# Hybrid attention layer on eight cores: sparse heads multiplied in pairs, a third bank for late projections, a scale on ScalarE, first reads and the layer norm's end in halves

## The chip, the cores and the metric

One Trainium2 chip, all eight cores, one launch. Each core owns 128 of the 1024 tokens and runs the same program on its own data. The metric is the device time of the slowest core in microseconds (us), and lower is better. TensorE (PE) multiplies into PSUM, VectorE (DVE), ScalarE (ACT) and GpSimd (POOL) work element by element, SyncE (SP) issues most transfers. They are in-order queues coupled by semaphores only.

## The reference, cut to what matters

```python
proj = x @ w_in + b_in          # qa,ka,va,ga: 8 heads of 128; qb: 8 heads; kb,vb: one head; gb; qi,ki,wi
ya = chunk_relpos_attention(qa, ka, va, rel_bias)         # group A: 9-chunk band, bias per head
qb, kb, qi, ki = rope(...)
yb = indexed_sparse_attention(qb, kb, vb, qi, ki, wi, topk)   # group B: 256 keys a query, shared key and value
y = concat([ya * silu(ga), yb * silu(gb)]) @ w_out
ple = sigmoid(x @ w_pg + b_pg) * (p @ w_ple)
return layer_norm(ALPHA * x + y + ple, ln_g, ln_b)        # d_model 2048, 1024 tokens
```

The selection of keys is done with a mask on the scores (32 rounds of the eight largest), so a sparse head multiplies all 1024 keys.

## The kernel before, in words

**Precision by splitting.** Every fp32 product is three products of fp32r parts (`product3`, L639): high by high, low by high, high by low. ACT casts the high part of each operand and DVE subtracts it to get the low part. For heads, the two parts of the turned probabilities lie side by side, so one 256-column matmul (L808) multiplies the value's high part with both, and a 128-column one (L809) the value's low part with the high probabilities.

**Weights in slabs.** Weights come in slabs of 128x1024 fp32 (512 KB) through a ring: SP issues the transfer (L552), ACT splits off the high part (`split_hi`, L828), DVE (or POOL, L603, for the K and V blocks) the low part (`split_lo`, L977), PE multiplies. Four split slots, and each side works three slabs ahead (`lead`). The ring has 5 raw slots (`RAW`). From the block QB1 on, when the transposed input `x_hi`/`x_lo` (memory `x_home`) is dead, 6 more lie in it (`SPARE`), and the first transfers into these wait for the last product of V7, the block ahead of QB1.

**The order** is one list, `SCHEDULE`, written by `make_schedule` and walked by every engine: slab steps ("mm") of the blocks K0, V0, QI0, ..., K7, V7, then the late part QB1, GB1, PG1, PLE1, PG2, PLE2, PG3, PLE3, OA0 to OA3, OB0 to OB3 (75 slabs). Stages of the heads hang at given steps. A dense head (0 to 7) hangs on its V block. A sparse head (8 to 15) starts every 45/7 steps after V7 (`B_PERIOD`), with the offsets of `B_STAGES`: scores, least, exp, norm (a reciprocal of the row sum), two turns (transposes of the probabilities, at `B_TURNS` 6 and 8), scale (gate row times inverse sum, DVE L1098), pv (PE: a transpose of the gate row L805 and then L808/L809), pv_sum (ACT copies one half L938, DVE adds the other L1103 and multiplies by the gate L1105), y_hi (ACT L952), y_lo (DVE L1244).

**PSUM.** Eight banks: 0 to 3 a ring for projections, 4 and 5 scores, 6 turns, 7 pv. In the late part the ring is banks 0 and 1, bank 2 takes every other pv, bank 3 every other turn. Three stretches matter below.

- *The first stage* multiplies the input by the first 328 columns of weights (kb, vb, ki, wi) in all eight banks, 16 steps of 8 token tiles, three matmuls each. Then `first_evac` (DVE L1011) reads the banks in two halves of three instructions, `ki_rope` turns ki, and K0 starts when the first half has been read.
- *V7 to QB1*: QB1 takes bank 0, which V7 has just used, so it waits for `v_evac` (DVE L1215, L1216). QB1's rows are then read by DVE (L1056) into `block_row`, rotated by POOL (`rotate_own`, L515 to L520), and only behind this in POOL's queue comes the load of the next bias row (L571, 256 KB) for GB1, which DVE needs to read GB1's bank (again L1056).
- *The end*: after each OB block DVE adds its bank to `row` (L1048) and takes statistics (L1051). The layer norm then runs three column blocks on DVE (L1253, L1265) and the fourth on ACT and POOL (L958, L618, L620).

## Time and profile before

| what | value |
|---|---|
| time, median of 3 runs | 591.66 us (590.08 to 592.92) |
| the profiled execution's own time | 592.91 us |
| its span, slowest core (3) | 591.1 us |
| spans of the eight cores | 586.2 to 591.1 us |
| busy share on core 3: PE, DVE, ACT, POOL | 94%, 72%, 47%, 19% |

The profiled execution took 1.8 us more than its span, and 1.25 us more than the median of the runs. Busy time of PE is modelled, since matmuls overlap; what counts is where it idles, and at which clock it was allowed to run.

### The profile page before, as it was taken

Reading aid. Unit: us, or ns where it says so; the run is one execution under the profiler, and the core shown is the slowest. Engines: PE = TensorE matmul, PEld = TensorE weight load, DVE = VectorE, ACT = ScalarE, POOL = GpSimd, SP = SyncE. Lnnn points to the kernel's source line nnn. Section 1 sums busy time; section 2 is a strip of 40 time slices with the busy share of each in tenths; the row PEclk is TensorE's granted clock in tenths of the full one; section 3 lists DMA queues with packets and bytes.
Section 4 is the critical chain, followed back from the end, with each engine's and each line's share of the span. In section 5 each row is a group of like instructions: output and inputs, shape, how many; then the busy total and the mean of one; then the engine's idle time right before and its main releaser. Section 6 shows DMA issues by size and latency. Waiting matters only on the chain.

```text
span 591.1 us, 8513 instructions; the slowest of 8 cores (586.2 to 591.1 us)
## 1 busy us (share of the span) xinstructions
PE 557.5 (94%) x3292; PEld 509.2 (86%) x3292; DVE 423.3 (72%) x620; ACT 277.3 (47%) x393; POOL 111.5 (19%) x82
## 2 busy tenths in 40 slices
PE   5989899988999999999999999999989999999991
PEld 5989899766899989989989989989978778888881
DVE  3685463796434777775877677777359899999996
ACT  4554322676432244244154154152256667677770
POOL 2000620002433007007007007009103200100002
PEclk9999999999999999999999999999989999999997
DMA  8858794898521328339238338246259998999911
GB/s 193 223 147 255 224 178 155 229 297 250 148 66 43 99 75 283 96 103 276 76 122 264 106 121 281 72 124 214 63 147 317 296 363 275 282 315 328 309 75 71
DMA packets 32440, 111.74 MB, mean 189 GB/s; under 512 B 3872, under 2 KB 6064, under 8 KB 32016
## 3 DMA queue, kind: packets, MB, share of 16 engines
q1 hardware_dynamic: 30096, 102.32, 56.6%
q0 software_dynamic: 2304, 8.88, 5.9%
q8 instruction: 26, 0.43, 0.3%
q14 instruction: 14, 0.11, 0.1%
HBM read 110.13 MB, written 1.05 MB: 188 GB/s over the span
## 4 chain that ended last, share of the span: by engine, by line
PE 69%; DVE 14%; DMA 7%; issue 4%; ACT 3%; POOL 1%; SPq 0%; DVEq 0%; ACTq 0%
PE banks L642 62%; DVE slab_lo L977 6%; PE banks L731 3%; DMA raw<-in_w_slabs 3%; DMA raw<-in_x_t 3%; PE banks L808 2%; DMA bias_row<-in_b_rows 2%; ACT slab_hi L828 1%; DVE prob_t L983 1%; PE banks L809 1%; DVE banks L1084 1%; ACT prob_t L834 1%; DVE y_prob L1215 1%; DVE x_lo L977 1%; PE banks L772 1%
## 5 line engine op out<-in xcount | busy, mean ns | idle before, releaser
L828 ACT CAST slab_hi<-raw 128x1024 fp32r<-128x1024 f32 (+2 forms) x163 | 151.9, 944 | 90.4 <-PE banks L642 50.7
L977 DVE TENSOR_TENSOR slab_lo<-raw,slab_hi 128x1024 fp32r<-128x1024 f32 (+2 forms) x131 | 136.5, 1059 | 31.4 <-ACT slab_hi L828 20.0
L642 PE MATMUL banks<-slab_hi,x_hi 128*128 128x512 f32 (+2 forms) x352 | 136.6, 388 | 5.6 <-DVE slab_lo L977 2.9
L642 PE MATMUL banks<-slab_hi,x_lo 128*128 128x512 f32 (+2 forms) x352 | 132.4, 376 | 0.0
L642 PE MATMUL banks<-slab_lo,x_hi 128*128 128x512 f32 (+2 forms) x352 | 132.1, 375 | 0.0
L603 POOL TENSOR_TENSOR slab_lo<-raw,slab_hi 128x1024 fp32r<-128x1024 f32 x32 | 77.5, 2445 | 254.6 <-ACT slab_hi L828 254.6
L642 PE MATMUL banks<-x_hi,slab_hi 128*128 128x384 f32 (+1 forms) x512 | 121.4, 313 | 1.8 <-DVE masks_band L1011 1.8
L642 PE MATMUL banks<-x_hi,slab_lo 128*128 128x384 f32 (+1 forms) x512 | 119.8, 310 | 0.0
L642 PE MATMUL banks<-x_lo,slab_hi 128*128 128x384 f32 (+1 forms) x512 | 119.8, 310 | 0.0
L642 PEld LDWEIGHTS banks<-x_hi,slab_hi 128*128 128x128 f32 x512 | 80.4, 189 | 2.6 <-issue 2.0
L642 PEld LDWEIGHTS banks<-slab_hi,x_hi 128*128 128x128 f32 x352 | 67.0, 190 | 17.7 <-DVE slab_lo L977 5.0
L642 PEld LDWEIGHTS banks<-x_lo,slab_hi 128*128 128x128 f32 x512 | 79.8, 189 | 0.0
L642 PEld LDWEIGHTS banks<-x_hi,slab_lo 128*128 128x128 f32 x512 | 79.8, 189 | 0.0
L642 PEld LDWEIGHTS banks<-slab_hi,x_lo 128*128 128x128 f32 x352 | 67.0, 190 | 11.5
L642 PEld LDWEIGHTS banks<-slab_lo,x_hi 128*128 128x128 f32 x352 | 67.2, 191 | 9.3
L977 DVE TENSOR_TENSOR slab_lo<-x_home,slab_hi 128x1024 fp32r<-128x1024 f32 x40 | 48.3, 1219 | 5.5 <-ACT slab_hi L828 5.2
L834 ACT CAST prob_t<-banks 128x512 fp32r<-128x512 f32 (+1 forms) x34 | 17.4, 512 | 69.0 <-PE banks L731 69.0
L828 ACT CAST slab_hi<-x_home 128x1024 fp32r<-128x1024 f32 x40 | 41.6, 1050 | 11.0 <-PE banks L642 11.0
L983 DVE TENSOR_TENSOR prob_t<-banks,prob_t 128x512 fp32r<-128x512 f32 (+1 forms) x34 | 20.1, 592 | 29.7 <-ACT prob_t L834 29.6
L1162 DVE MAX8 best<-score 128x8 f32<-128x1024 f32 x32 | 39.2, 1224 | 1.9 <-DVE block_row L1056 0.2
L1157 DVE MATCH_REPLACE8 score<-best,score 128x1024 f32<-128x1024 f32 x32 | 38.7, 1209 | 0.0
L919 ACT ACTIVATE y_prob<-banks,low 128x640 f32<-128x640 f32 (+1 forms) x16 | 15.3, 957 | 34.2 <-DVE low L1084 34.2
(179 smaller groups left out, 576.9 us busy)
## 6 DMA issues: line engine op xcount, KB each, us to landing
raw<-in_w_slabs SPq DMA_DIRECT2D x132, 512.0 KB, 5.7
x_home<-in_w_slabs SPq DMA_DIRECT2D x40, 512.0 KB, 9.3
raw<-in_x_t SPq DMA_DIRECT2D x15, 512.0 KB, 5.5
bias_row<-in_b_rows POOLq DMA_DIRECT2D x13, 256.0 KB, 6.2
raw<-in_w_first SPq DMA_DIRECT2D x16, 164.0 KB, 4.7
row<-in_x_own POOLq DMA_DIRECT2D x1, 1024.0 KB, 16.4
toeplitz<-in_toep POOLq DMA_DIRECT2D x8, 128.0 KB, 5.1
kv_b<-in_ln_g POOLq DMA_DIRECT2D x1, 1024.0 KB, 11.7
```

Source lines behind the costliest of these rows:

```text
L603: nc.gpsimd.tensor_tensor(l, raw_of(done)[:, at], f(h), ALU.subtract).then_inc(pool_lo_ok, 1)
L642: last = nc.tensor.matmul(o, ll if p == 2 else lh, rl if p == 1 else rh, start=first and p == 0 and opens, stop=final and p == 2 and closes)
L731: last = nc.tensor.transpose(o, t, i)
L772: nc.tensor.matmul(s_ps[:, at], qi[odd][:, t, :], ki_hi[:, at], start=True, stop=False)
L808: nc.tensor.matmul(two(pv_ps[:, 0:2 * P]), vh, pt[:, i, :, :], start=i == 0, stop=False)
L828: last = nc.scalar.copy(h, raw_of(n)[:, at])
L834: last = nc.scalar.copy(dst, src)
L919: nc.scalar.activation(prob_of(h)[:, 0:tiles_of(h) * P], s_ps[:, score_cols(h)], ACT.Exp, bias=low[:], scale=-1.0, accum_out=total[:]).the ...
L977: last = nc.vector.tensor_tensor(l, raw_of(n)[:, at], f(h), ALU.subtract)
L983: last = nc.vector.tensor_tensor(dst, src, f(h), ALU.subtract)
L1157: nc.vector.match_replace(out=score[:], in_to_replace=best[:], in_values=score[:], imm_value=TAKEN).then_inc(picked, 1)
L1162: nc.vector.max(best[:], score[:]).then_inc(picked, 1)
```

## The change

**Sparse heads in pairs.** The probabilities of heads 2p and 2p+1 are turned into one buffer (`pair_pt`), four parts side by side. `pair_pv` multiplies a pair with 8 matmuls of 512 columns and 8 of 256, in bank 7 alone. The gate rows of a pair are transposed in a turn bank (`pair_gate`, which now is a turn stage), and sum, gate product and split run once for a pair on 256 columns. The buffer lies in the dead `x_hi`/`x_lo`, where two spare slab slots were. Those two lie in the dead `prob_t` now and can be used once head 7's pv is done, so the late ring has 9 slots (5 and 4, `X_SLOTS`) in its first two rounds and 11 after that. **Three banks** (0 to 2) serve the late projections, and QB1 begins in bank 1, which K7 used. **The scale** by the inverse sum runs on ACT, its factor 0.5 goes into DVE's gate product; for dense heads it hangs one step later. **First reads in halves**: DVE reads banks 0 to 3 as soon as token tile 3 of the last step is done (`first_half`), `ki_rope` does its rotation ahead of two small copies, and ki's first turn hangs one step later. **The tail**: each OB block is added and counted in two halves of 256 columns, OB3's half blocks go to two banks and the first half ends three half slabs before the second; all of the layer norm runs on DVE, and the last column block is finished and stored in halves. `freq` lies in `row` now, so the load of `row` waits for the angle tables.

```diff
+X_SLOTS = 4
...
-    _m = (_n - LATE_SLAB) % (RAW + SPARE)
+    _m = _n - LATE_SLAB
+    if _m >= RAW + X_SLOTS:
+        _m = (_m - RAW - X_SLOTS) % (RAW + SPARE)
...
-LATE_RING, PV_BANK_2, TURN_BANK_2 = 2, 2, 3
+LATE_RING, TURN_BANK_2 = 3, 3
...
-        EARLY_READ, _ring = dict(_last), 0
+        EARLY_READ, _ring = dict(_last), 1
...
-B_STAGES = {"scores": 0, "least": 1, "exp": 2, "norm": 3, "scale": 8, "pv": 10, "pv_sum": 11, "y_hi": 13, "y_lo": 14}
+B_STAGES = {"scores": 0, "least": 1, "exp": 2, "norm": 3, "scale": 8}
...
+PAIR_STAGES = {"pair_pv": 10, "pair_sum": 11, "pair_gate": 11, "pair_hi": 13, "pair_lo": 14}
...
-    stages += [(k0 + 2, ("ki_turn", 0)), (k0 + 4, ("ki_turn", 1)), (k0 + 5, ("kb_rope",)), (k0 + 7, ("masks",))]
+    stages += [(k0 + 3, ("ki_turn", 0)), (k0 + 4, ("ki_turn", 1)), (k0 + 5, ("kb_rope",)), (k0 + 7, ("masks",))]
...
-                stages.append((end[b], ("evac", b)))
+                stages.append((end[b] + (b == "OB2"), ("evac", b)))
...
-    freq = sb("freq", [P, FREQS])
+    freq = row[:, 0:FREQS]
...
+    row_pieces = [slice(j * COL, (j + 1) * COL) for j in range(3)] + [slice(3 * COL, 3 * COL + HALF), slice(3 * COL + HALF, D_MODEL)]
...
+        at = B_AT["slabs"] + X_SLOTS // 2 * SLAB
+        return (x_hi, x_lo)[r][:, at:at + 2 * SLAB].rearrange("p (t c q) -> p t c q", t=4, c=4)
...
-                if n >= LATE_SLAB + RAW + SPARE:
+                rounds = LATE_SLAB + 2 * (RAW + X_SLOTS)
+                if n >= rounds + SPARE - X_SLOTS:
                     wait_lo(sp, n - RAW - SPARE)
+                elif n >= rounds:
+                    sp.wait_ge(pv_ok, H_A)
+                elif n >= LATE_SLAB + RAW + X_SLOTS:
+                    wait_lo(sp, n - RAW - X_SLOTS)
...
+                pool.wait_ge(arg_ok, len(TABLE_AT))
...
+                    if k == KT - 1 and t == KEY_TILES // 2 - 1:
+                        last.then_inc(first_half, 1)
...
+                if b == "OB3":
+                    if start:
+                        pe.wait_ge(exp_ok, H_A + H_B)
+                    parts = {3: [(3, 0), (2, 1), (3, 1)], 2: [(2, 0)]}.get(s, [(s, 0), (s, 1)])
+                    for slab, half in parts:
+                        wh, wl = slab_parts(FIRST_SLAB[b] + slab)
+                        for i in range(2):
+                            at = slice(i * COL + half * HALF, i * COL + (half + 1) * HALF)
+                            to = (banks_[0], bank[SCORE_BANK])[half][:, 0:HALF]
+                            last = product3([(to, *y_parts(H_A + 2 * slab + i), wh[:, at], wl[:, at], True, True)],
+                                            (slab, i) == (0, 0), (slab, i) == (3, 1))
+                        if (slab, half) == (3, 0):
+                            last.then_inc(last_half, 1)
+                    last.then_inc(proj_done if s == 3 else slab_used, 1)
...
+                    last.then_inc(pv_ok, 1)
+                elif what == "pair_gate":
+                    p = step[1]
+                    pe.wait_ge(scaled, H_A + 2 * p + 2)
+                    turn_tiles(step, [(t_tiles[:, i, :], gate_rows[:, bass.ts(2 * p + i, P)], ident[:]) for i in range(2)])
+                elif what == "pair_pv":
+                    p = step[1]
+                    h = H_A + 2 * p + 1
+                    pe.wait_ge(turn_read, turn_no("turn", h, 1) + 1)
+                    pe.wait_ge(b_lo, b_parts.index("v") + 1)
+                    pe.wait_ge(y_ok, H_A + p)
+                    for i in range(KEY_TILES):
+                        vh, vl = value_parts(h, i)
+                        probs = pair_pt(i // 4)[:, i % 4]
+                        nc.tensor.matmul(pv_ps.rearrange("p (c q) -> p c q", c=4), vh, probs, start=i == 0, stop=False)
+                        last = nc.tensor.matmul(pair_ps[:, :, 0:P], vl, probs[:, 0:4:2, :], start=False, stop=i == KEY_TILES - 1)
...
+                elif what == "scale":
+                    h = step[1]
+                    act.wait_ge(norm_ok, h + 1)
+                    act.wait_ge(gated, GATES.index(g_block(h)) + 1)
+                    at = bass.ts(h % H_A, P)
+                    nc.scalar.activation(gate_rows[:, at], gate_rows[:, at], ACT.Copy, scale=inv[:]).then_inc(scaled, 1)
...
-                    if h:
+                    if h == 0:
+                        act.wait_ge(dots_ok, H_IDX)
+                    elif h < H_A:
...
+                        act.wait_ge(proj_done, DONE_AT["V7"])
+                        if h >= H_A + 2:
+                            act.wait_ge(pv_ok, H_A + (h - H_A) // 2)
+                    turned_hi(step, [(prob_t(h, r, 0), t_tiles[:, 0:len(turned_tiles(h, r)), :])])
...
+                elif what == "pair_sum":
+                    p = step[1]
...
+                        act.wait_ge(yb_lo, p)
+                    nc.scalar.copy(two(pv_sum[:]), pair_ps[:, :, P:2 * P]).then_inc(half_ok, 1)
...
+                elif what == "pair_hi":
+                    p = step[1]
+                    act.wait_ge(y_ok, H_A + p + 1)
+                    nc.scalar.copy(pair_y(p)[0], pv_sum[:]).then_inc(yb_hi, 1)
...
-                    act.wait_ge(root_in, 2)
-                    at = slice(LN_VECTOR * COL, D_MODEL)
-                    nc.scalar.activation(row[:, at], row[:, at], ACT.Identity, bias=dev[:, 3:4], scale=dev[:, 2:3]).then_inc(unit_ok, 1)
...
-                dve.wait_ge(slab_used, FIRST_ITEMS)
...
+                    if half:
+                        dve.wait_ge(slab_used, FIRST_ITEMS)
+                    else:
+                        dve.wait_ge(first_half, 1)
...
+                    if what == "OB":
+                        for half in range(2):
+                            to = slice(at.start + half * HALF, at.start + (half + 1) * HALF)
+                            if b == "OB3" and half == 0:
+                                dve.wait_ge(last_half, 1)
+                            else:
+                                dve.wait_ge(proj_done, a)
+                            part = bank[SCORE_BANK][:, 0:HALF] if b == "OB3" and half else src[:, bass.ts(half, HALF)]
+                            ch.link(nc.vector.tensor_tensor(row[:, to], part, row[:, to], ALU.add))
+                            stat = nc.vector.bn_stats(stats[:, 2 * number(b) + half, :], row[:, to])
+                            if half:
...
-                nc.vector.tensor_scalar(gate_rows[:, at], gate_rows[:, at], inv[:], 0.5, ALU.mult, ALU.mult).then_inc(scaled, 1)
...
+                ch.link(nc.vector.tensor_tensor(pv_sum[:, 0:P], pv_ps[:, 0:P], pv_sum[:, 0:P], ALU.add))
+                nc.vector.scalar_tensor_tensor(y_f[:, bass.ts(h, P)], pv_ps[:, 2 * P:3 * P], 0.5, pv_sum[:, 0:P], ALU.mult, ALU.mult).then_inc(y_ok, 1)
...
+            def pair_product(step, t_ps):
+                p = step[1]
+                dve.wait_ge(half_ok, H_A + p + 1)
+                ch.link(nc.vector.tensor_tensor(two(pv_sum[:]), pair_ps[:, :, 0:P], two(pv_sum[:]), ALU.add))
+                dve.wait_ge(turn_hi, TURNS.index(step) + 1)
+                nc.vector.scalar_tensor_tensor(pv_sum[:], t_ps[:, 0:2 * P], 0.5, pv_sum[:], ALU.mult, ALU.mult).then_inc(y_ok, 1)
+                dve.wait_ge(y_ok, H_A + p + 1)
+                dve.sem_inc(turn_read, 1)
...
+                elif what == "pair_lo":
+                    p = step[1]
...
-                    for j in range(LN_VECTOR):
-                        if j:
-                            centred(j)
+                    for at in row_pieces:
+                        if at.start and at.start % COL == 0:
+                            centred(at.start // COL)
                         ch.wait()
-                        at = bass.ts(j, COL)
```

The order of three places, as built. First, PE in the late part: one sparse head's pv before (`prob_t` is the turned probabilities, `x_hi`/`x_lo` hold the shared value), the first four of its sixteen products,

```order
L805 MATMUL banks<-ident,gate_rows 128x128
L808 MATMUL banks<-prob_t,x_hi 128x256
L809 MATMUL banks<-prob_t,x_lo 128x128
L808 MATMUL banks<-prob_t,x_hi 128x256
L809 MATMUL banks<-prob_t,x_lo 128x128
```

and a pair's, after the change, its last two products, the next slab and the pair's gate transposes:

```order
L854 MATMUL banks<-x_lo,x_hi 128x512
L855 MATMUL banks<-x_lo 128x2x128
L663 MATMUL banks<-slab_hi,x_hi 128x512
L663 MATMUL banks<-slab_lo,x_hi 128x512
L663 MATMUL banks<-slab_hi,x_lo 128x512
L663 MATMUL banks<-slab_hi,x_hi 128x512
L663 MATMUL banks<-slab_lo,x_hi 128x512
L663 MATMUL banks<-slab_hi,x_lo 128x512
L769 MATMUL banks<-ident,gate_rows 128x128 x2
```

There are 16 products for two heads instead of 32, and the transposes of the gates stand one slab behind them instead of ahead. Second, DVE where GB1's bank is read (`block_row<-banks,bias_row`), before,

```order
L1103 TENSOR_TENSOR pv_sum<-banks,pv_sum 128x128
L1105 TENSOR_TENSOR pv_sum<-banks,pv_sum 128x128
L977 TENSOR_TENSOR slab_lo<-x_home,slab_hi 128x1024
L983 TENSOR_TENSOR x_lo<-banks,x_hi 128x512
L983 TENSOR_TENSOR prob_t<-banks,prob_t 128x4x128
L977 TENSOR_TENSOR slab_lo<-x_home,slab_hi 128x1024
L1056 TENSOR_TENSOR block_row<-banks,bias_row 128x512
L1084 ISA banks,low<-banks,score 128x1024
L1084 ISA low 128x1
L977 TENSOR_TENSOR slab_lo<-x_home,slab_hi 128x1024
L1244 TENSOR_TENSOR x_lo<-pv_sum,x_hi 128x128
L1098 TENSOR_SCALAR gate_rows<-gate_rows,inv 128x128
```

and after:

```order
L1036 TENSOR_TENSOR slab_lo<-x_home,slab_hi 128x1024 x3
L1042 TENSOR_TENSOR x_lo<-banks,x_hi 128x512
L1042 TENSOR_TENSOR x_hi<-banks,x_hi 128x4x128
L1036 TENSOR_TENSOR slab_lo<-x_home,slab_hi 128x1024
L1130 TENSOR_TENSOR block_row<-banks,bias_row 128x512
L1158 ISA banks,low<-banks,score 128x1024
L1158 ISA low 128x1
L1036 TENSOR_TENSOR slab_lo<-x_home,slab_hi 128x1024
L1042 TENSOR_TENSOR x_lo<-banks,x_lo 128x4x128
```

Head 8's sum, product, split and scale are gone from this stretch. The read of GB1 has kept its place, one slab behind the first turn of head 9, and head 9's second turn stands behind it. Third, DVE at the end of the program, from OB3's second half on, after the change:

```order
L1117 TENSOR_TENSOR row<-banks,row 128x256
L1118 BN_STATS stats<-row 128x6
L1320 BN_AGGR mean_var<-stats 128x2
L1321 TENSOR_SCALAR dev<-mean_var 128x1
L1326 SCALAR_TENSOR_TENSOR row<-row,mean_var,kv_b 128x512
L1331 RECIPROCAL dev<-dev 128x1
L1336 SCALAR_TENSOR_TENSOR row<-row,dev,masks_band 128x512
L1326 SCALAR_TENSOR_TENSOR row<-row,mean_var,kv_b 128x512
L1336 SCALAR_TENSOR_TENSOR row<-row,dev,masks_band 128x512
```

Before, add and statistics had 512 columns there, three blocks were normalised on DVE; now two more blocks of such pairs follow, the last with its second instruction in two halves (`128x256 x2`).

## Rows read from the trace of the kernel before

**Rows 1.** All cores: span and mean granted TensorE clock

```profile
core 3: 591.1 us, clock 0.988
...
core 7: 588.4 us, clock 0.993
```

**Rows 2.** Waits of PE over the span, core 3: in total, times, longest

```profile
PE banks L642 <- DVE y_prob L1216: 2.1, 1, 2.1
...
PE banks L642 <- DVE masks_band L1011: 1.8, 1, 1.8
...
PE banks L805 <- DVE prob_t L983: 1.5, 2, 0.8
```

**Rows 3.** Busy time by stretch: PE, PEld, DVE, ACT, POOL, then granted clock, DMA share, GB/s

```profile
71.00:74.00 3.00, 3.00 (x12) 3.00 (x13) 2.96 (x6) 0.00 (x0) 3.00 (x3) 0.54 0.76 191
...
436.00:440.00 4.00, 4.00 (x15) 3.17 (x14) 1.44 (x2) 1.32 (x2) 0.00 (x0) 0.57 0.99 313
440.00:460.00 20.00, 20.00 (x99) 16.61 (x98) 18.59 (x22) 14.72 (x19) 6.51 (x5) 1.00 0.98 308
...
500.00:560.00 60.00, 59.90 (x320) 50.33 (x320) 55.95 (x81) 43.18 (x60) 1.59 (x3) 1.00 0.96 304
```

**Rows 4.** The first stage's end in PE's and DVE's timelines: start, duration

```profile
67.23 0.31 PE L642 MATMUL banks<-slab_hi,x_hi 128*128 128x320 f32 x1
...
68.85 0.31 PE L642 MATMUL banks<-slab_hi,x_lo 128*128 128x328 f32 x1
...
69.20 1.29 DVE L1011 TENSOR_TENSOR kv_b<-banks,block_row 128x512 f32<-128x512 f32 x2 [7.53 <-PE banks L642]
70.41 0.41 DVE L1011 TENSOR_TENSOR masks_band<-banks,block_row 128x256 f32<-128x256 f32 x1
```

**Rows 5.** The chain that ended last, within 433 to 478 us: start, duration, piece

```profile
435.56 2.17 PE banks L642 x6
...
452.57 0.69 DVE block_row L1056
...
453.34 1.64 POOL block_row L515
...
461.40 9.81 DMA bias_row<-in_b_rows
...
475.31 0.33 PE banks L805
```

**Rows 6.** Waits of ACT on core 7, 434 to 456 us

```profile
ACT slab_hi L828 <- DMA x_home<-in_w_slabs: 0.5, 1, 0.5
```

**Rows 7.** The page's transfers: issuer, count, KB each, median us to landing

```profile
x_home<-in_w_slabs SPq DMA_DIRECT2D x40, 512.0 KB, 9.3
...
bias_row<-in_b_rows POOLq DMA_DIRECT2D x13, 256.0 KB, 6.2
```

**Rows 8.** PE's timeline around head 14's pv

```profile
540.58 0.39 PE L642 MATMUL banks<-slab_hi,x_lo 128*128 128x512 f32 x1
540.81 0.27 PE L805 MATMUL banks<-ident,gate_rows 128*128 128x128 f32 x1
...
542.71 0.45 PE L642 MATMUL banks<-slab_hi,x_hi 128*128 128x512 f32 x1
```

**Rows 9.** Groups by line and shape, 437 to 591 us: count, busy us, mean ns

```profile
L1048 DVE TENSOR_TENSOR row<-banks,row 128x512 f32<-128x512 f32 x8 | 5.5, 686 | 2.1 <-PE banks L642 2.1
...
L1103 DVE TENSOR_TENSOR pv_sum<-banks,pv_sum 128x128 f32<-128x128 f32 x9 | 2.5, 282 | 0.0
```

**Rows 10.** DVE in the timeline of the program's end

```profile
579.41 0.69 DVE L1048 TENSOR_TENSOR row<-banks,row 128x512 f32<-128x512 f32 x1 [1.82 <-PE banks L642]
...
582.16 0.74 DVE L1265 SCALAR_TENSOR_TENSOR row<-row,dev,masks_band 128x512 f32<-128x512 f32 x1
...
583.60 1.63 DVE L1265 SCALAR_TENSOR_TENSOR row<-row,dev,masks_band 128x512 f32<-128x512 f32 x1
...
586.93 0.75 DVE L1265 SCALAR_TENSOR_TENSOR row<-row,dev,masks_band 128x512 f32<-128x512 f32 x1
```

More of the change, by code:

```diff
@@ L170, in make_schedule @@
             first, late = (k1 + 4, 0) if n == 0 else (start[b] + 1, 1)
-            stages += [(first, ("scores", n)), (first + 1, ("least", n)), (first + 2, ("exp", n)), (first + 3, ("norm", n)), (first + 3, ("scale", n)),
+            stages += [(first, ("scores", n)), (first + 1, ("least", n)), (first + 2, ("exp", n)), (first + 3, ("norm", n)), (first + 4, ("scale", n)),
                        (first + 4 + late, ("turn", n, 0)), (first + 5 + late, ("turn", n, 1))]
@@ L197, in make_schedule @@
         sooner = 1 if i == H_B - 1 else 0
-        stages += [(at + n - sooner * (what in ("y_hi", "y_lo")), (what, H_A + i)) for what, n in B_STAGES.items()]
+        stages += [(at + n, (what, H_A + i)) for what, n in B_STAGES.items()]
+        if i % 2:
+            stages += [(at + n - sooner * (n > 11), (what, i // 2)) for what, n in PAIR_STAGES.items()]
         stages += [(at + n, ("turn", H_A + i, r)) for r, n in enumerate(B_TURNS)]
-    assert at + B_STAGES["pv"] <= end["OA3"]
+    assert at + PAIR_STAGES["pair_pv"] <= end["OA3"]
     for n, stage in sorted(stages, key=lambda s: s[0]):
@@ L219 @@
 GATES = [s[1] for s in ORDER_OF["gate"]]
-assert HEADS == list(range(H_A + H_B)) == [s[1] for s in ORDER_OF["pv"]]
+assert HEADS == list(range(H_A + H_B)) and [s[1] for s in ORDER_OF["pv"]] == list(range(H_A))
 def turn_no(*stage):
@@ L357, in build_program @@
     as_tiles = lambda t_ps: t_ps.rearrange("p (t q) -> p t q", q=P)
-    late_pv = lambda h: h > H_A and h % 2 == 1
-    pv_of = lambda h: bank[PV_BANK_2 if late_pv(h) else PV_BANK]
+    pv_ps = bank[PV_BANK]
+    pair_ps = pv_ps.rearrange("p (a c) -> p a c", a=2)
     first_ps = lambda half, a, b: banks[:, 4 * half:4 * half + 4, a:b]
@@ L414, in raw_of @@
             return raw[:, slot, :]
-        at = (slot - RAW) % 2 * X_COLS + B_AT["slabs"] + (slot - RAW) // 2 * SLAB
+        i = slot - RAW
+        at = i % 2 * X_COLS + B_AT["slabs"] + i // 2 * SLAB if i < X_SLOTS else 2 * X_COLS + (i - X_SLOTS) * SLAB
         return x_home[:, at:at + SLAB]
@@ L555, in _ @@
                 slab(n)
-            for j in range(D_MODEL // COL):
-                if j < LN_VECTOR:
-                    sp.wait_ge(row_out, j + 1)
-                else:
-                    sp.wait_ge(row_last, 1)
-                sp.dma_start(out_dram[:, bass.ts(j, COL)], row[:, bass.ts(j, COL)]).then_inc(out_done, 16)
-            sp.wait_ge(out_done, 16 * D_MODEL // COL)
+            for j, at in enumerate(row_pieces):
+                sp.wait_ge(row_out, j + 1)
+                sp.dma_start(out_dram[:, at], row[:, at]).then_inc(out_done, 16)
+            sp.wait_ge(out_done, 16 * len(row_pieces))
         @block.gpsimd
@@ L1246, in _ @@
                     ch.wait()
+                    dve.wait_ge(bank_read, DONE_AT["OB3"])
                     ch.link(nc.vector.bn_aggr(mean_var[:], stats[:]))
```

108 lines of the change are left out of this document (43 added, 65 removed).

## The prediction

> **What bounds the kernel now.** I read the spans of the cores first. The slowest core, 3, sets the time, and the eight lie within 1% [rows 1], so a term counts as far as the slow cores all get it. Then PE's waits: two single waits of some 2 us each, one ahead of K0 (for DVE's L1011, first reads) and one ahead of QB1 (for L1216, V7's reads), and 1.5 us at two sparse heads' pv [rows 2]. Between these PE runs without a gap, so the kernel is bound by PE's work, and a saving counts where it takes PE's work or its waits away. Third, the stretches: right behind both waits the granted clock is 0.54 and 0.57, that is mostly the lower level of 1.2 GHz after a full 2.4 ahead, and from 440 on it is back at 1.00 [rows 3]. Each wait is thus paid twice. In the late part DVE is busy 18.6 of 20 us and later 56 of 60 [rows 3], a second engine near its bound, which matters for what PE may gain there. Last the chain: between QB1 and head 9's pv it leaves PE altogether. DVE reads QB1 at 452.57, POOL rotates from 453.34 to 461.40, behind it the bias row for GB1 is loaded for 9.81 us, and DVE's stall on it leads to the pv at 475.31 [rows 5].
>
> **First reads in halves.** DVE's first half takes from 69.20 to 70.82, 1.62 us. The last twelve products, those of token tiles 4 to 7, begin at 67.23 and the last at 68.85 [rows 4]. Started 0.35 us behind tile 3's last one, as the read now is behind tile 7's, the half is done at about 69.05, when PE ends. The wait of 1.8 us [rows 2] goes, and with it the low clock: 0.46 x 3 us = 1.4 us in the first stretch and a little after it, 1.6 us. Gain on core 3: 3.4 us. Core 7 has hardly lost clock (0.993 in the mean [rows 1]) and gets the wait alone, some 1.9. ki's rotation comes 1.6 us earlier in DVE's queue and its turn one step later, so it isn't what is late next. The load of `row` waits for tables that are done long before; nothing. Bounds: 1.8 to 3.5.
>
> **QB1 in bank 1.** The wait of 2.1 us and 0.43 x 4 = 1.7 us of clock [rows 2, 3] make 3.8 at most. But V7's own rows must still be read and turned: head 7's v turn hangs one slab into QB1, and DVE's reads end where QB1 began before, at 435.5 [rows 5], so about 0.6 us comes back there, and DVE's queue in the next 15 us is nearly full [rows 3]. What moves ahead is DVE's chain to QB1's read, by about 2.3 us on core 3. The slabs for QB1's end can't be asked for before V7 ends. On core 7 ACT already waits for one of them [rows 6], so it gains next to nothing, I take 0.3. Range 0 to 3.8.
>
> **Pairs.** A head's gate transpose and pv take from 540.81 to 542.71, 1.90 us, and a 512-column product takes 540.81 - 540.58 = 0.23 [rows 8]. The sixteen products alternate 256 and 128 columns, 1.9/16 = 0.118 each. A 256-column product costs at least the 0.118 and at most the 0.147 of one of 320 columns (1.62/11 [rows 4]); I take 0.118, the nearer in columns. A pair costs 8 x 0.23 + 8 x 0.118 = 2.8, and two transposes, each 0.27 alone [rows 8] but overlapping, 0.3: 3.1 instead of 3.8. Gain 0.7 a pair, 2.8 for four. DVE: three 128-column instructions a head at 0.28 become three of 256 a pair; between 0.282 and 0.686 for 512 [rows 9] that is 0.42, so 1.7 becomes 1.3 a pair, and the scale, as short as these, 0.3 a head, moves to ACT. Some 4 us of DVE's late work go and keep pace with PE. ACT takes eight scales more and fewer, longer copies, and has room [rows 3]. For dense heads the scale stands on ACT ahead of its first turn, where it waits for DVE's reciprocal. That stands in DVE's queue where it stood, ahead of PE's turn, and PE's list shows no wait there that DVE's relief could shorten much, so nothing either way; if each of the eight cost its own 0.3 us it would be 2.4, which goes into rival 2.
>
> Now the place that speaks against it. Head 8's pv used to lie between QB1 and GB1. Without it PE reaches GB1's end 1.9 us sooner, while the bias row still comes 452.57 to 471.21, 18.6 us after QB1's read starts. DVE's queue then stands at GB1's read, with head 9's second turn behind it, and the pair's pv waits for that turn. From QB1's read to the pv it was 475.31 - 452.57 = 22.7 us; less 0.4 for the scale and split that stood there, 22.3. So up to that pv the change gains 0.4 and not 1.9, and the pv itself then costs 2.8 instead of 1.9: 0.4 - 0.9 = -0.5. In this the two old waits of 1.5 us [rows 2] have turned into one of about 3: 1.5 and head 8's 1.9, less 0.4. The other three pairs give 0.7 each, 2.2. Pairs in total: 1.7 on core 3, the same on core 7 within 0.3. A PE wait of 3 us may cost clock again, up to 1.7 as behind the other two, hidden in part since DVE is late too: 0.5. Net 1.2. Bounds: 0 (clock in full) and 2.8 + 1.5 = 4.3 (the bias in time).
> The Trainium skill (DMA: Bandwidth & Descriptors, Queues, rings and completion order) has each DMA engine take turns between its queues packet by packet. By that the bias row, on a queue of its own, wouldn't wait behind the slabs; the 9.81 us measured beside the slabs under way disagrees.
>
> **Nine ring slots** instead of 11 in two rounds, and three banks: no wait of PE's for a transfer exists in the late part [rows 2], and at 308 GB/s [rows 3] a slab takes 512 KB/308 = 1.7 us, so nine slots cover 15 us against 9.3 from issue to landing [rows 7]. Nothing. The third bank takes away no wait but QB1's.
>
> **The end.** OB3 in 256-column pieces: 48 x 0.118 = 5.7 us for 24 x 0.23 = 5.5, +0.2 (7.1 and +1.6 by the 320-column ones). The halved add and statistics cost DVE 4 x 0.42 for 2 x 0.69, +0.3 a block, and DVE feeds PE there without slack: +0.3. Behind PE's end: from 579.41 to the end of 586.93 + 0.75 = 587.68 it is 8.3 us [rows 10]. After: 0.9 for half an add and half the statistics, 1.3 to the first L1265 (582.16 - 579.41 less 1.4), then three pairs of instructions at 583.60 - 582.16 = 1.44, then two halves, 0.9. That is 7.4, for the instructions of 1.63 us that ran beside POOL's are gone: -0.9. The last transfer goes out alone and not behind another, -0.4. Net -0.8.
> By the Trainium skill (TensorE: Matmul & The Clock Gate, Back-to-back issue gap) a 256-column product at 2.4 GHz takes 0.109 us, an estimate of 5.2 us for OB3 in place of my 5.7; with it the end gains 0.5 more.
>
> **Sum.** Core 3: 3.4 + 2.3 + 1.2 + 0.8 = 7.7, 591.1 - 7.7 = 583.4. Core 7: 1.9 + 0.3 + 1.2 + 0.8 = 4.2, 588.4 - 4.2 = 584.2, now the slowest. The profiled execution took 592.91, 1.8 above its span, so 586.0 for such an execution; the median of the runs lies 1.25 lower, 584.7. I say **584.5 us**.
>
> **Rivals.**
> 1. *The bias row comes in time* (chance 0.2): nine slots mean a shorter queue, and its usual landing is 6.2 us [rows 7], 3.6 less than in the chain. Then most of the wait of 3 us goes, 2.6, and the 0.5 of clock: 3.1 more, 581.4. Against it: DMA is busy 98% there [rows 3]. The rule of the Trainium skill above speaks for it.
> 2. *Most of it stays hidden* (0.1): only PE's first wait goes, without clock (1.9), the transfers behind V7 eat QB1's gain on all cores, the new wait takes 3 us and 1.7 of clock, pairs give 0: 591.66 - 1.9 = 589.8, about no change. Also here: other stalls between 104 and 150 us swallow the first gain, or the changed copies don't overlap as written.
> 3. *Slower: the short ring starves PE* (0.04). Place: QB1 to PG1, the 18 slabs of two rounds. A slot's round is landing plus split and wait; x_home's 9.3 is a median, and if a round took 9 x 1.7 = 15.3 us plus 0.5 us for each slab, PE would lose 0.5 x 18 = 9 us, more than the 7.2 of all gains: 584.5 + 9 = 593.5. It decides from 0.4 us a slab on. Against it: landing and split together took less with 11 slots, and the queue shortens with the slots.
>
> **Numbers.** Forecast case 0.66, rivals 0.2, 0.1, 0.04. The range reaches from rival 1 with QB1's gain in full on core 7 too, cut at 579.5, to just short of rival 2 (589.0). What a measurement can tell from no change is 0.5%, 588.7. Faster: the forecast but for 0.01, rival 1 and 0.02 of rival 2's spread, 0.87. Same: the rest of rival 2, that 0.01 and 0.01 of rival 3, 0.1. Slower 0.03.
>
> **What would show it.** PE without a wait at K0 and at QB1, the clock at 1.00 there; DVE's L1130 for GB1 waiting 2 to 4 us for the bias row, and PE's pair pv behind it about 3 us; pair pv 2.8 us; DVE without any 1.6 us instruction at the end. The forecast falls if the clock drops elsewhere on every core, if ACT waits for slabs behind V7 for more than 1 us each, or if no bias wait shows.

## The result, and the profile after

The changed kernel takes 587.31 us, median of 7 runs (584.85 to 588.72), the kernel before 591.66 (590.08 to 592.98) measured beside it: a ratio of 0.9938, 95% interval 0.9919 to 0.9956. That is 4.35 us faster, where 7.2 had been forecast. A second measurement, beside the experiments, gave 0.9934 (0.9919 to 0.9948).

The profiled execution took 588.72 us. Its cores:

```profile
core 0: 582.0 us, clock 0.992
core 1: 586.9 us, clock 0.990
...
core 6: 580.8 us, clock 0.994
core 7: 585.0 us, clock 0.991
```

All eight spans are shorter (mean 583.0 us, before 588.2) and the granted clock is a little higher in the mean (0.992, before 0.988), though not on core 7 (0.991, before 0.993 [rows 1]). The slowest core is now core 1; the rows below are of it, if nothing else is said.

To see where the time went, each core's span is cut at PE's own landmarks, and the stretches are averaged over the eight cores (us). "V7" runs from the end of the first products to V7's end, "QB1", "GB1" and "PG1" each to the end of the block of that name, "last" from PG1's end to the start of PE's last product, "end" from there to the end of the span. Pair 0's pv lies within PG1's stretch; before, head 8's lay in GB1's and head 9's in PG1's.

```
              V7      QB1    GB1    PG1    last    end
before       363.14  17.23  18.88  15.95  92.46  12.42
after        359.81  15.40  17.05  18.61  93.89  10.44
difference    -3.33  -1.83  -1.83  +2.66  +1.43  -1.98
```

So three places gain: before V7's end, at QB1, and behind PE's last product. GB1 gains head 8's pv and PG1 pays it back. And the longest late stretch, with three pairs in it, grew by 1.4 us instead of shrinking. These are two single executions: in the experiments below, variants that leave the part up to V7's end alone differ there by up to 1.4 us.

**The two old waits are gone.** The timeline of PE and DVE around K0:

```profile
68.49 0.31 PE L663 MATMUL banks<-slab_hi,x_lo 128*128 128x328 f32 x1
68.91 0.53 PE L663 MATMUL banks<-x_hi,slab_hi 128*128 128x384 f32 x2
```

```profile
67.14 1.29 DVE L1073 TENSOR_TENSOR kv_b<-banks,block_row 128x512 f32<-128x512 f32 x2 [5.83 <-PE banks L663]
68.35 0.42 DVE L1073 TENSOR_TENSOR masks_band<-banks,block_row 128x256 f32<-128x256 f32 x1
68.84 1.29 DVE L1073 TENSOR_TENSOR kv_b<-banks,block_row 128x512 f32<-128x512 f32 x2
```

DVE reads the first half under the last products, and K0's first product starts 0.42 us behind the start of the last of them. The windows of busy time (PE, PEld, DVE, ACT, POOL, granted clock, DMA share, GB/s) show the clock at 1.00 where [rows 3] had 0.54:

```profile
69.00:74.00 5.00, 5.00 (x35) 5.00 (x36) 4.96 (x6) 0.94 (x1) 5.00 (x3) 1.00 0.65 201
...
480.00:560.00 80.00, 77.39 (x367) 61.95 (x367) 71.64 (x90) 56.43 (x76) 2.13 (x4) 1.00 0.95 302
```

The second of these rows is the bad news: in the late stretch, where PE had no gap [rows 3], it now idles 2.6 us of 80, while DVE is busy 71.6.

**New waits.** PE's waits from 434 to 575 us (in total, times, longest):

```profile
PE banks L663 <- DVE slab_lo L1036: 3.4, 5, 0.7
PE banks L854 <- DVE x_lo L1042: 2.2, 2, 2.0
PE banks L663 <- DVE x_lo L1316: 0.3, 1, 0.3
```

The same view of before had nothing for slab_lo here. Of the 2.2 us, 2.0 are at pair 0's pv, and the chain that ended last shows whose they are:

```profile
447.17 0.61 DVE block_row L1130
...
447.85 1.65 POOL block_row L541
...
455.94 9.31 DMA bias_row<-in_b_rows
...
465.33 0.06 DVE block_row L1130
...
465.94 1.22 DVE banks L1158
...
467.22 1.08 DVE slab_lo L1036
468.30 0.61 DVE x_lo L1042
468.91 0.04 issue
468.95 0.77 PE banks L854
```

QB1 is read at 447, POOL rotates, the row for GB1 is asked for at 455.94 and takes 9.31 us; DVE stands still until 465.33 and reaches the turn that the pv needs at 468.30. The pv starts 21.8 us after QB1's read (before 22.7 [rows 5]), and PE has waited 2.0 us. On the other cores this wait is between 0.3 us or less (core 3) and 2.7 us (core 2); the clock falls behind it on two, 1 and 2.

The waits for slab_lo are of another kind. ACT's and DVE's timelines ahead of one of them:

```profile
509.00 1.05 ACT L874 CAST slab_hi<-x_home 128x1024 fp32r<-128x1024 f32 x1
511.50 1.11 ACT L965 ACTIVATE y_prob<-banks,low 128x1024 f32<-128x1024 f32 x1 [1.45 <-DVE low L1158]
...
512.60 1.98 ACT L874 CAST slab_hi<-x_home 128x1024 fp32r<-128x1024 f32 x2
```

```profile
507.93 0.68 DVE L1251 SCALAR_TENSOR_TENSOR block_row<-block_row,banks 128x512 f32<-128x512 f32 x1
508.64 0.69 DVE L1254 SCALAR_TENSOR_TENSOR row<-row,block_row 128x512 f32<-128x512 f32 x1
509.25 0.42 DVE L1316 TENSOR_TENSOR x_lo<-pv_sum,x_hi 128x256 fp32r<-128x256 f32 x1
509.59 0.68 DVE L1042 TENSOR_TENSOR x_lo<-banks,x_lo 128x512 fp32r<-128x512 f32 x1
510.19 1.22 DVE L1158 CUSTOM_DVE_ANT_0 banks<-banks,score 128x1024 f32<-128x1024 f32 x1
...
513.67 1.23 DVE L1036 TENSOR_TENSOR slab_lo<-x_home,slab_hi 128x1024 fp32r<-128x1024 f32 x1 [1.13 <-ACT slab_hi L874]
514.82 0.15 DVE L1165 RECIPROCAL inv<-total 128x1 f32<-128x1 f32 x1
514.89 1.21 DVE L1036 TENSOR_TENSOR slab_lo<-x_home,slab_hi 128x1024 fp32r<-128x1024 f32 x1
```

Read it backwards. PE starts again at 514.95, 0.7 us late, when the low part that DVE began at 513.67 is done. DVE was idle before it, for ACT's high part of that slab; ACT had stood 1.45 us at the exp, with the slab queued behind; the exp needs `low`, the result of DVE's least (L1158), and DVE got to that at 510.19 only, behind four instructions of gate, pair and turn.

**The end.** DVE behind PE's last product, which starts at 576.67:

```profile
568.29 5.75 DVE L1036 TENSOR_TENSOR slab_lo<-x_home,slab_hi 128x1024 fp32r<-128x1024 f32 x5
...
576.99 0.42 DVE L1117 TENSOR_TENSOR row<-banks,row 128x256 f32<-128x256 f32 x1 [0.48 <-PE banks L663]
...
579.38 0.75 DVE L1336 SCALAR_TENSOR_TENSOR row<-row,dev,masks_band 128x512 f32<-128x512 f32 x1
...
583.73 0.88 DVE L1336 SCALAR_TENSOR_TENSOR row<-row,dev,masks_band 128x256 f32<-128x256 f32 x2
```

The first row gives DVE's pace, 5.75/5 = 1.15 us a slab. No instruction of 1.6 us is left, and from 576.99 to DVE's end at 584.61 it is 7.6 us, before 8.3 [rows 10]. From there to the end of the span it is 2.3 us, before 3.4 (591.1 - 587.68): the last piece, half as large, goes out alone.

### The profile page after: what moved, and what is told of

The parts are those of the page before. It is cut to its first block, busy times and chain, and to the rows that moved or that the text cites. A ratio compares the mean times of both kernels' runs of the same rounds, so it can differ in the third digit from the quotient of the medians.

```text
span 586.9 us, 8422 instructions; the slowest of 8 cores (580.1 to 586.9 us)
## 1 busy us (share of the span) xinstructions
PE 555.6 (95%) x3252; PEld 505.7 (86%) x3252; DVE 421.6 (72%) x602; ACT 280.4 (48%) x400; POOL 108.8 (19%) x80
## 4 chain that ended last, share of the span: by engine, by line
PE 66%; DVE 15%; DMA 8%; issue 4%; ACT 4%; POOL 1%; SPq 0%; DVEq 0%; ACTq 0%
PE banks L663 59%; DVE slab_lo L1036 5%; PE banks L769 3%; DMA raw<-in_x_t 3%; DMA raw<-in_w_slabs 2%; ACT slab_hi L874 2%; DMA x_home<-in_w_slabs 2%; PE banks L854 2%; DMA bias_row<-in_b_rows 2%; PE banks L838 1%; DVE prob_t L1042 1%; PE banks L855 1%; DVE x_lo L1036 1%; DVE banks L1158 1%; ACT banks L913 1%
## 5 line engine op out<-in xcount | busy, mean ns | idle before, releaser
L663 PE MATMUL banks<-slab_hi,x_hi 128*128 128x512 f32 (+3 forms) x360 | 138.4, 384 | 7.2 <-DVE slab_lo L1036 5.7
L663 PE MATMUL banks<-slab_hi,x_lo 128*128 128x512 f32 (+3 forms) x360 | 134.0, 372 | 0.0
L663 PE MATMUL banks<-slab_lo,x_hi 128*128 128x512 f32 (+3 forms) x360 | 133.6, 371 | 0.0
L663 PEld LDWEIGHTS banks<-slab_hi,x_hi 128*128 128x128 f32 x360 | 68.6, 191 | 21.2 <-DVE slab_lo L1036 10.5
L663 PEld LDWEIGHTS banks<-slab_hi,x_lo 128*128 128x128 f32 x360 | 68.6, 191 | 11.2
L663 PEld LDWEIGHTS banks<-slab_lo,x_hi 128*128 128x128 f32 x360 | 68.8, 191 | 8.8
L1042 DVE TENSOR_TENSOR prob_t<-banks,prob_t 128x512 fp32r<-128x512 f32 (+1 forms) x18 | 9.2, 511 | 28.1 <-ACT prob_t L880 28.1
L880 ACT CAST prob_t<-banks 128x512 fp32r<-128x512 f32 (+1 forms) x18 | 8.0, 444 | 43.4 <-PE banks L769 43.4
## 6 DMA issues: line engine op xcount, KB each, us to landing
row<-in_x_own POOLq DMA_DIRECT2D x1, 1024.0 KB, 15.4
```

Source lines behind the costliest of these rows:

```text
L663: last = nc.tensor.matmul(o, ll if p == 2 else lh, rl if p == 1 else rh, start=first and p == 0 and opens, stop=final and p == 2 and closes)
L880: last = nc.scalar.copy(dst, src)
L1042: last = nc.vector.tensor_tensor(dst, src, f(h), ALU.subtract)
```

## The experiments

Each kernel is an edit of the changed one and was timed beside the kernel before; the figure behind "Measured" is the ratio to it, with its 95% interval. The first four ran on one chip, the others later and on others, so they are compared by these ratios. A ratio of 0.001 is 0.6 us, and the intervals reach 0.7 to 1.4 us to either side, so a difference under some 2 us is read together with the waits and with "V7 to last". This is the time from V7's end to the start of PE's last product, mean of eight cores of one profiled execution: 144.5 in the kernel before, 144.7 in a0_after and 144.95 in the changed kernel's execution above.

**a0_after: the changed kernel itself.** 

> The changed kernel itself, beside the others on one chip, as the point to compare with. Both theories: 0.991 to 0.996 of the kernel before, the slowest core's span some 4 us shorter; PE waits at pair 0's pv on L854 between 0.8 and 2.2 us, and three to five waits of 0.75 to 0.9 us for DVE's slab_lo L1036 between 450 and 560 on each core.

Measured: 0.9934 (0.9919 to 0.9948), V7 to last 144.68. The wait at pair 0's pv (by core from 0.3 us or less to 2.5) and those for slab_lo are there. Core 1:

```profile
PE banks L854 <- DVE x_lo L1042: 2.8, 2, 2.5
PE banks L663 <- DVE slab_lo L1036: 2.7, 4, 0.7
```

**e3_whole_reads: the first reads undone.**

```diff
 def first_evac():
-                    if half:
-                        dve.wait_ge(slab_used, FIRST_ITEMS)
-                    else:
-                        dve.wait_ge(first_half, 1)
+                    dve.wait_ge(slab_used, FIRST_ITEMS)
```

> The changed kernel, but the first reads wait for all sixteen items again. Theory A (the first term of the prediction): the wait of 1.8 to 2.0 us ahead of K0 is back on every core, with the lower clock behind it on most, 3 us more than the changed kernel (ratio to before 0.998). Rival B (the stalls between 104 and 150 swallow the gain): PE waits at K0 again but catches up by 150, under 1 us more.

Measured: 0.9986 (0.9974 to 0.9999), 0.52% or 3.1 us over a0_after. PE's wait of some 1.9 us ahead of K0 is back on all cores, and on four of eight the lower clock behind it (slowest core, 7):

```profile
71.00:74.00 3.00, 3.00 (x13) 3.00 (x14) 2.96 (x6) 0.00 (x0) 3.00 (x3) 0.57 0.66 208
```

In its profiled execution QI0 begins 2.0 us later after the first products than in a0_after, and 0.8 of that comes back between QI0 and V7's end. So the term is real, and of the size forecast in the time, which the slowest core sets. In the mean of the eight cores it is smaller: 2.1 us over all executions timed (584.1 for 582.0), and 1.2 at V7's end in the profiled one, where rival B thus holds for 0.8 of 2.0.

**e1_bias_first: the bias row ahead of the rotation.**

```diff
                     pool.wait_ge(bank_read, DONE_AT[step[1]])
+                    if step[1] == "QB1":
+                        bias_load("GB1")
                     rotate_own(nc.gpsimd, ch, HEAD_DIM // 2, D_IDX // 2)...
-                if s == (3, 0) and b in BIASED[1:]:
+                if s == (3, 0) and b in BIASED[1:] and b != "GB1":
```

> POOL asks for GB1's bias row ahead of QB1's rotation, so some 8 us sooner. Theory A (the bias row is what pair 0's pv waits for): DVE's wait for bias_row at GB1's read, 0.4 to 3.2 us by core, is gone, PE's wait at pair 0's pv falls from 0.8 to 2.2 us to 0.4 us, and with it the drop of the clock behind it on the cores that had one; 1 to 2 us less than the changed kernel. Rival B (the row is late because 16 DMA engines are full of slabs): it lands later than its rotation allows all the same, no gain. Rival C (DVE is simply full there): DVE's wait goes but PE's stays, no gain.

Measured: 0.9914 (0.9899 to 0.9929), V7 to last 143.94. DVE doesn't wait for the row at GB1's read on any core. PE's waits, core 4:

```profile
PE banks L665 <- DVE slab_lo L1038: 4.3, 6, 1.0
PE banks L665 <- DVE x_lo L1318: 0.3, 1, 0.3
PE banks L856 <- DVE x_lo L1044: 0.3, 1, 0.3
```

The wait at pair 0's pv is gone on every core, and so is the fall of the clock behind it. Part of it is back as waits for slab_lo between 450 and 457, now up to 1.0 us each. Theory A, with a share of C: PG1's stretch is 1.7 us shorter, GB1's 0.9 longer. The timed gain is 1.2 us, with intervals that overlap.

**e2_exp_late: exp and reciprocal a step later.**

```diff
-B_STAGES = {"scores": 0, "least": 1, "exp": 2, "norm": 3, "scale": 8}
+B_STAGES = {"scores": 0, "least": 1, "exp": 3, "norm": 4, "scale": 8}
```

> ACT's exp and DVE's reciprocal of each sparse head stand one step later, so that ACT splits one slab more ahead of the exp. Theory A (ACT stands at the exp for DVE's least, 1.5 to 2.4 us a head, and the slabs queued behind it come late): the PE waits of 0.75 to 0.9 us for slab_lo behind GB1 and at 453 to 456 go or fall under 0.3 us, 3 us less than the changed kernel. Rival B (slabs land late because the ring has nine slots): waits stay, as ACT then waits for the transfer. Rival C (DVE is full, whatever the order): the waits turn up elsewhere, time within 0.5 us of the changed kernel.

Measured: 0.9934 (0.9911 to 0.9956), V7 to last 145.73; as a0_after. PE's waits, core 4:

```profile
PE banks L854 <- DVE x_lo L1042: 4.8, 2, 3.6
PE banks L663 <- DVE slab_lo L1036: 0.7, 1, 0.7
```

The forecast of 3 us less was wrong. The waits for slab_lo behind GB1 do vanish, so they came from the order around the exp, and behind PG1 1.4 us is gained (92.48 for 93.89). But the exp's delay goes down the chain to the turn, and at pair 0, where the bias row is late already, PE waits 2.0 to 3.8 us and pays clock on six of eight cores: PG1's stretch is 21.4 us for 18.4.

**e7_bias_exp: both.** 

> Both edits at once: GB1's bias row ahead of the rotation, exp and reciprocal of sparse heads a step later. The exp edit alone took away the PE waits for slab_lo (3 x 0.8 us behind GB1) and lengthened the waits at the pairs' pv (2.97 to 3.75 us at pair 0, 1.39 instead of 0.42 at pair 1); the bias edit alone took away the pv wait at pair 0. Theory A (two separate causes): no wait above 1.4 us between 440 and 575, none of the drops of the clock at 463 to 470, stalls behind GB1 1.4 us less than in the changed kernel; 0.989 to 0.9905 of the kernel before. Rival C (DVE's amount of work sets the pace, only the place of the waits moves): as the bias edit alone, 0.9914.

Measured: 0.9901 (0.9882 to 0.9921), V7 to last 142.31: 2.4 us less than a0_after, more than the bias edit alone (0.7) and the exp edit alone (-1.1) together. PG1's stretch is 16.75, the last one 92.47, and no core shows a drop of the clock between 440 and 570. Two causes, as A says, and the second edit pays only once the first is in.

**e9_pv_later: e7 with the pair's steps one later.** The numbers in `PAIR_STAGES` become 11, 12, 12, 14, 15. 

> The faster version (bias row first, exp a step later) with all steps of a pair one step later. Theory A (at pair 1 PE waits for a turn that comes 1.39 us late, and a step of 1.38 us covers it): that wait goes, 1.4 us less, 0.988 of before. Rival C (DVE is behind by then, and PE meets it at the next slab): the wait of 1.4 us turns up as waits for slab_lo, same time.

Measured: 0.9880 (0.9859 to 0.9902), V7 to last 141.92. PE's waits, core 3:

```profile
PE banks L665 <- DVE slab_lo L1038: 2.0, 4, 0.8
PE banks L665 <- DVE x_lo L1318: 1.5, 1, 1.5
```

All waits at the pairs' pv are gone, but in their place PE waits three or four times for slab_lo: rival C for the most part, 0.4 us gained. The longest on seven of the cores is now at OB, for the last pair's low part (L1318). This is the fastest version tried, some 3 us below the changed kernel (0.9934 - 0.9880), though its interval touches that of e7_bias_exp.

**e10_fill: idle work where the single pv's stood.**

```diff
+        if i % 2 == 0:
+            stages.append((at + 10, ("fill", i // 2)))
...
+                elif what == "fill":
+                    p = step[1]
+                    pe.wait_ge(y_ok, H_A + p)
+                    kh = key_parts(H_A, 0, 4 * P)[0]
+                    for i in range(8):
+                        nc.tensor.matmul(pv_ps, kh[:, 0:P], kh, start=True, stop=True)
```

> The changed kernel with eight products of 512 columns that nobody reads, 8 x 0.23 = 1.84 us of PE, put in at each even sparse head, where its own pv stood before the pairing: 7.4 us of work in all. Theory D (with the pv's in pairs PE runs ahead of ACT and DVE in the stretch without one, and then waits; the waits lie where the work was taken out): the waits for slab_lo of 0.8 us, the 0.42 us at pair 1's pv, and most of pair 0's wait fill up, 3.5 to 4.5 of the 7.4 us are hidden, the time is 3 to 4 us over the changed kernel, 0.9985 to 1.000 of before. Rival (the waits come from the order of ACT's and DVE's queues alone): all of 7.4 us more, 1.006.

Measured: 0.9961 (0.9937 to 0.9985), 1.6 us over a0_after; V7 to last 146.10, 1.4 more. Of 7.4 us of added PE work 6 cost nothing. Where the waits were (slowest core, 5):

```profile
PE banks L862 <- DVE x_lo L1050: 0.9, 1, 0.9
PE banks L665 <- DVE slab_lo L1044: 0.5, 1, 0.5
```

More was hidden than theory D gave it. PE is not what bounds the late part of the changed kernel: most of what the pairing freed there had nothing to be freed for.

**e12_less: a quarter less of the low split on DVE.**

```diff
                 for at, h, l in item_parts(n):
+                    if n >= LATE_SLAB + 4:
+                        at, h, l = slice(0, 768), h[:, 0:768], l[:, 0:768]
```

> The changed kernel, in which DVE computes the low parts of 768 of the 1024 columns only for each slab from QB1's fifth on (the rest of the low part is left as it was, so that part of the product is left out); PE, ACT and the transfers do all they did. DVE has 0.3 us less for each of some 70 slabs. Theory C/D (DVE's work between two pairs' pv is what PE waits for): the waits for slab_lo of 0.8 us and the 0.42 us at pair 1's pv go, from V7's end to the last product 2.5 us or more below the changed kernel's 144.7, 0.989 to 0.990 of before. Rival (ACT, which stands at the exp with slabs queued behind it, is the late one): the exp still waits for a scores row and a least that PE and DVE deliver as before, waits of 0.5 us and more stay, 0.992 or more.

Measured: 0.9884 (0.9861 to 0.9908), V7 to last 141.38, 3.3 us less. Core 0:

```profile
PE banks L663 <- DVE slab_lo L1038: 3.6, 5, 1.7
PE banks L854 <- DVE x_lo L1044: 2.1, 2, 1.6
```

The time fell by as much as C and D say, yet waits of 0.5 to 0.7 us at the exp's places stay on all cores, as the rival has it. (The 1.7 on core 0 is another matter: ACT waited 4.9 us for a transfer there. This core's last stretch took 95.4 us, those of the other seven 91.6, where a0_after has 93.9.) Amount (DVE) and order (ACT's queue behind the exp) both count; neither theory alone is enough.

**e8_pool: e7, with POOL splitting every sixth late slab.**

```diff
     if n >= LATE_SLAB:
-        return False
+        return n - LATE_SLAB >= 10 and (n - LATE_SLAB) % 6 == 4
```

> The faster version (bias row first, exp a step later) with POOL splitting every sixth late slab from the eleventh on, which takes 1.14 us of DVE's queue for each of ten slabs or so. Theory C (what is left of PE's waits is DVE's amount of work): the wait of 1.39 us at pair 1's pv goes, from V7's end to the last product 1.5 to 2 us less, 0.987 of before. Rival (POOL's split takes 2.45 us instead of DVE's 1.22 and comes late itself): PE waits on POOL's slabs, no gain or a loss of up to 3 us.

Measured: 0.9975 (0.9959 to 0.9990), V7 to last 147.24, 4.9 us over e7_bias_exp. Not for the rival's reason (PE waits 0.6 us for POOL). DVE's timeline and POOL's on core 1:

```profile
506.38 2.38 POOL L632 TENSOR_TENSOR slab_lo<-x_home,slab_hi 128x1024 fp32r<-128x1024 f32 x1 [10.41 <-ACT slab_hi L876]
...
506.64 4.33 DVE L1038 TENSOR_TENSOR slab_lo<-x_home,slab_hi 128x1024 fp32r<-128x1024 f32 x2
```

Two splits that take 2.35 us elsewhere take 4.33. The durations of one (min/median/max, 500 to 515 us) show that a single one took all of the excess:

```profile
L1038 DVE TENSOR_TENSOR slab_lo<-x_home,slab_hi x5: 1211/1226/3198, 498.9 to 509.8; 128x1024 fp32r<-128x1024 f32 x5
```

So it goes for the whole run: POOL took eleven splits, 11 x 1.22 = 13.4 us of DVE's work, and DVE's own splits beside them took 12.8 us more than usual on this core (11.5 to 12.9 on the others). The relief was paid back on DVE, so this experiment says nothing on theory C. What makes it 4.9 us slower, and not just as fast, is shown in part only: on every core PE waits 2.1 us for slab_lo at 509 to 514, and the clock falls behind it on three.

**e4_bank0: QB1 in bank 0 again.**

```diff
-        EARLY_READ, _ring = dict(_last), 1
+        EARLY_READ, _ring = dict(_last), 0
```

> The changed kernel with QB1 back in bank 0, so that PE waits for V7's read again (three late banks stay). Theory A (QB1's early start is given back in DVE's queue before 456): a wait of some 2.3 us at QB1 returns, the one of 1.0 us at head 7's second v turn and one or two of 0.9 us at 453 to 456 go, from V7's end to the last product within 1 us of the changed kernel on cores of full clock; 0.993 to 0.996 of before. Rival (the prediction's second term, a gain that lasts): 2.3 us and the clock more, 0.997 to 0.999.

Measured: 0.9960 (0.9944 to 0.9976), 1.5 us over a0_after; V7 to last 145.90, 1.2 more. The wait of 2.1 us is back on every core, the clock behind it falls on three (0, 3 and 5). Between the two theories: QB1's stretch is 1.8 us longer, of which 1.2 to 1.5 counts.

**e5_scale_dve: the scale on DVE for all heads.** The step moves from ACT's block to DVE's, as `tensor_scalar` by `inv`. 

> The changed kernel with the scale of the gate rows on DVE for all sixteen heads again. Theory A (the prediction: DVE is the fuller engine in the late part): each sparse head's slab splits come 0.3 us later, PE's waits behind QB1 grow by 0.3 us a head, 2 us more in all, 0.996 to 0.997 of before. Rival (ACT's queue, whose exp blocks the slabs, is the tighter one and the scale of 0.40 us on it costs): 1 to 2 us less than the changed kernel, 0.990 to 0.992.

Measured: 0.9956 (0.9942 to 0.9969), 1.3 us over a0_after; V7 to last 145.75, 1.1 more. DVE is the tighter of the two, as theory A has it, at half of its price. For this one and e4_bank0 the intervals overlap a little with that of a0_after; V7 to last is what separates them.

**e6_end_whole: OB3 in 512 columns.** The branch for OB3 in `project` is left out, and both halves of DVE's read wait for `proj_done`. 

> The changed kernel, but OB3 is made in 512 columns again and DVE reads both halves behind its end. Theory A (the prediction: halves of OB3 cost PE 0.2 us and spare DVE one half behind PE's end): last product 0.2 us sooner, from it to the end of the span 0.8 us more, 0.6 us more in all, ratio 0.994 to 0.995. Rival (256-column pieces cost 0.147 us each as the 320-column ones do): OB3's product 1.6 us shorter, the whole faster than the changed kernel by 0.8 us.

Measured: 0.9961 (0.9944 to 0.9978). In the profiled execution the last stretch is 0.39 us shorter and the end 0.83 longer (11.29 for 10.46), 0.44 net as forecast; the timed difference to a0_after is 1.6 us, with intervals that overlap a little. The pieces pay; by how much beyond 0.4 us stays open.

## Why the prediction was partly wrong

The direction and the range held; the size was 7.2 us for 4.35. By its own steps, against the table of stretches:

1. *First reads in halves*, 3.4 us on core 3 and 1.9 on core 7. Right in kind, and in size somewhere in between: by e3_whole_reads 3.1 us in the time and 2.1 on the mean of the cores. The table's 3.3 us up to V7's end is more than this edit gives (1.2 there in e3_whole_reads); whether the rest is another part of the change or the scatter of single executions stays open.
2. *QB1 in bank 1*, 2.3 on core 3 and 0.3 on core 7. On core 3 about right: its stretch is 2.8 us shorter (18.2 to 15.4), and DVE's queue gives part back, as forecast: in e4_bank0, 0.6 of 1.8 us by the last product. On the mean of the cores it is 1.8 us, 1.5 in the time by e4_bank0. On core 7 too low: QB1's stretch is 15.4 us on all eight cores, before 16.65 on core 7. The transfers behind V7's end, which I took to be the limit there, weren't one.
3. *Pairs, up to pair 0's pv*, half a microsecond lost and as much again by the clock. Right in kind, and in size on the mean: GB1 and PG1 together +0.8, but between -1.0 and +3.5 by core. The bias row, the drop of the clock on some cores and a pv of 2.8 us are in the trace; the wait forecast at 3 us is 2 us or more on five of sixteen cores in two executions and shorter on the rest; where nothing holds it up, the pair's sixteen products take 2.81.
4. **The step that failed: "The other three pairs give 0.7 each, 2.2."** The saving of PE's work is there (two times 1.90 became 2.81 and two turns), but the last stretch grew by 1.4 us instead of shrinking by 2.2 less OB3's 0.2. The difference of 3.4 us is more than the whole miss of 2.9. It rests on the sentence that some 4 us of DVE's late work "go and keep pace with PE". DVE did lose work, but PE took its own out in one lump: the eight single pv's of 1.9 us, one every six or seven slabs, had been the pauses in which ACT and DVE caught up. In pairs the pause comes every thirteen slabs. In the stretch without one PE asks for a slab every 6 x 0.23 = 1.38 us, DVE needs 1.15 of it for the split alone, and the least comes behind gate, pair and turn. e10_fill shows it from PE's side (6 of 7.4 us of added work are free), e12_less from DVE's (0.3 us less a slab gives 3.3), e2_exp_late from the order (the waits go with a step's shift of the exp). No run has both the other order and the lighter split, so the 3.4 us can't be shared out between them: the order gives 1.4 back in this stretch, the lighter split 2.3 on seven cores. I had read "DVE busy 56 of 60" and used it for the cover of QB1's gain, but not for the pairs.
5. *The end*, 0.8 net. Better than forecast: the end is 2.0 us shorter, and OB3's pieces cost 0.4 of it in the stretch ahead (e6_end_whole, forecast 0.2), so 1.6. The 0.3 forecast for the halved statistics has no run of its own. DVE's part was right (7.6 us for 7.4), the last transfer gained 1.1 and not 0.4.
6. *Scale on ACT, nine slots, third bank*, nothing or only through DVE. The scale was underrated: 1.3 us by e5_scale_dve, part of what keeps the late part from being worse. ACT does wait for one slab behind V7, 1.3 to 2.3 us on four cores (1, 3, 5 and 7; on the others not at all), which the prediction had named as a sign against it; but between 434 and 449 us PE has no wait on these cores, so ACT's is covered, and rival 3 didn't come.

Rival 2 came nearest for the pairs, with nothing, but by a wait and a drop of the clock at one place. What happened was that PE came to wait for DVE and ACT all along the late part, which no rival held, and the pairs cost time there. That the result lies in the range is luck as far as the pairs go: the range reached almost to rival 2, and the end gave some 0.8 us more than forecast.

Of the Trainium skill's rule on queues (DMA: Bandwidth & Descriptors, Queues, rings and completion order), the runs say the same as before: asked for alone on its queue, GB1's row took 9.31 us here, and 6.3 to 8.3 us by core in e1_bias_first. What helped was to ask sooner. And of its 0.109 us for a 256-column product (TensorE: Matmul & The Clock Gate, Back-to-back issue gap): OB3's are 0.12 apart, as the prediction took them, so here the measurement decides.

## What to carry to other kernels

When work is taken from the engine that never waits, ask what the other engines did in that time: an engine at 93% that just kept up can become the one waited for, and a saving lumped into fewer, larger pieces takes the pauses away even where its sum is small. Filling the freed time with idle work is a cheap test of whether it was worth anything. In a queue in order, look at what stands behind an instruction that waits for another engine (here two slabs behind an exp), and mend the chains from the front: the second edit paid only after the first.

## What the runs showed of the hardware

A split on POOL beside one on DVE: DVE's took 3.2 us for 1.22. Started 0.26 us behind POOL's, it ended at about 509.84, 1.1 us after POOL's end at 508.76, as if it had stood still until POOL was through. The Trainium skill (SBUF — State Buffer, Who interferes with whom) has this: an instruction of VectorE with both inputs in SBUF contends with one of GpSimd that reads SBUF, and the one that started first keeps the port for its whole length. By it the slabs given to POOL save DVE nothing wherever the two overlap. This trace agrees: on core 1, each of the ten DVE splits that began while POOL was at one ended 1.08 to 1.10 us behind POOL's end.

A wait of PE of some 2 us drops the granted clock to its lower level on some cores and not on others: ahead of K0 (1.8 to 1.9 us) on six of eight before and on four of eight in e3_whole_reads; ahead of QB1 (2.1 us) on three of eight before and in e4_bank0; at pair 0's pv behind waits of 2.0 to 2.7 us on four cores of two executions of the changed kernel but not on a fifth with 2.1, in e2_exp_late on six of eight, where all waited 2.0 to 3.8. Behind waits of 1.6 us and less at this pv it fell on no core. Terms for the clock are thus best given as a share of the cores.
